# Index products of the next query tile, spread over all DSA steps of this one

**Profiler page.** How to read it: one execution, slowest core, us unless ns; L and a number is a source line. 1 busy time by engine, 2 the same in 40 slices (tenths; PEclk the granted TensorE clock), 3 DMA queues, 4 the chain that set the end, 5 groups by cost and what they waited for, 6 DMA issues and landing times.

```text
span 1748.9 us, 36232 instructions; the slowest of 8 cores (1734.7 to 1748.9 us)
## 1 busy us (share of the span) xinstructions
PE 1296.2 (74%) x10979; PEld 644.7 (37%) x11124; DVE 1215.6 (70%) x1911; ACT 1105.7 (63%) x1411; POOL 749.7 (43%) x854
## 2 busy tenths in 40 slices
PE   2566656666676778878787878787877878879896
PEld 1333333443333333333333333333433334334442
DVE  3555555532878788888787879797887978779600
ACT  3333333335555667777768686877778687687774
POOL 3345554357776575455353535353241531310201
PEclk9888888888787879888898899998998999777888
DMA  8434433341001110010101010101000000000001
GB/s 220 111 107 117 129 110 104 91 108 44 17 14 41 41 41 15 28 41 2 41 3 40 6 36 3 40 2 41 1 29 14 3 28 1 11 18 1 25 2 37
DMA packets 37607, 77.08 MB, mean 44 GB/s; under 512 B 6832, under 2 KB 16048, under 8 KB 37168
## 3 DMA queue, kind: packets, MB, share of 16 engines
q1 hardware_dynamic: 37424, 74.75, 14.7%
HBM read 66.34 MB, written 8.39 MB: 43 GB/s over the span
## 4 chain that ended last, share of the span: by engine, by line
PE 45%; ACT 17%; DVE 17%; issue 14%; POOL 4%; DMA 2%; DVEq 1%; ACTq 1%; POOLq 0%; SPq 0%
PE p_pp L601 24%; PE p_ff L601 11%; ACT s_ET L877 8%; PE p_oo L601 8%; DVE s_SC L1080 4%; PE p_ff L604 3%; DVE s_kbufa L1072 2%; ACT s_junk L877 2%; ACT s_xna L877 2%; DVE s_xna L1076 2%; POOL s_ktmpb L1408 1%; DVE s_junk L1254 1%; DMA s_wst<-w 1%; DMA s_rawT<-wK 1%; DVE s_SC L1072 1%
## 5 line engine op out<-in xcount | busy, mean ns | idle before, releaser
L877 ACT ACTIVATE s_ET<-p_pp 128x1024 bf16<-128x1024 f32 x644 | 650.5, 1024 | 140.5 <-PE p_oo L601 136.5
L1254 DVE TENSOR_SCALAR_CACHE_REDUCE s_junk<-s_SC,s_thr 128x512 uint8<-128x512 f32 (+14 forms) x165 | 429.9, 2605 | 20.0 <-DVE s_thr L1080 1.1
L601 PEld LDWEIGHTS p_oo<-s_Vaug,s_ET 128*128 128x128 bf16 x4960 | 235.0, 103 | 185.2 <-issue 129.7
L601 PE MATMUL p_oo<-s_Vaug,s_ET 128*128 128x65 bf16 x4960 | 278.6, 203 | 7.5 <-ACT s_OcmpA L877 5.6
L1080 DVE SCALAR_TENSOR_TENSOR s_SC<-s_junk,s_wi,s_SC 128x512 f32<-128x512 bf16 (+1 forms) x213 | 191.6, 899 | 72.1 <-ACT s_junk L877 54.3
L601 PE MATMUL p_pp<-s_QnT,s_KT 64*128 64x512 bf16 x696 | 148.7, 421 | 73.6 <-ACT s_ET L877 69.1
L877 ACT ACTIVATE s_junk<-p_ff 128x1024 bf16<-128x1024 f32 (+1 forms) x142 | 139.5, 982 | 80.3 <-DVE s_SC L1080 44.9
L601 PE MATMUL p_pp<-s_i,s_negd 128*128 128x512 bf16 x480 | 168.5, 425 | 12.7 <-issue 12.2
L601 PE MATMUL p_pp<-s_QdT,s_KT 64*128 64x512 bf16 x544 | 119.0, 427 | 59.4 <-ACT s_ET L877 51.8
L1386 POOL TENSOR_TENSOR s_ktmp2b<-s_kqi,s_csb 128x128 f32<-128x128 f32 x15 | 6.8, 456 | 356.2 <-ACT s_wi L877 354.1
L601 PE MATMUL p_ff<-s_wQb,s_hTb 128*128 128x512 bf16 (+1 forms) x596 | 148.2, 382 | 14.9 <-ACT s_hTb L877 9.1
(11 more groups left out here) (177 smaller groups left out, 2249.3 us busy)
## 6 DMA issues: line engine op xcount, KB each, us to landing
s_xta<-x_all SPq DMA_DIRECT2D x32, 512.0 KB, 5.6
s_wst<-wQ SPq DMA_DIRECT2D x32, 291.5 KB, 4.8
s_wst<-w SPq DMA_DIRECT2D x32, 256.0 KB, 4.7
s_xt<-x_own SPq DMA_DIRECT2D x16, 512.0 KB, 3.6
s_xr<-x_own SPq DMA_DIRECT2D x16, 512.0 KB, 3.7
y<-s_xr SPq DMA_DIRECT2D x16, 512.0 KB, 2.6
s_wst<-wO SPq DMA_DIRECT2D x16, 256.0 KB, 4.3
s_csa<-cs_all SPq DMA_DIRECT2D x32, 64.0 KB, 2.9
```

The source lines that it names most:

```text
L601: return e.matmul(out, lhsT=lhsT, rhs=rhs, start=start, stop=stop, skip_group_check=True)
L877: return e.activation(out=out, in_=in_, func=func, **kw)
L1254: e.tensor_scalar(out=junk8[:, 0:n], in0=SC[:, 0:n], scalar1=thr[:, 0:1], scalar2=None, op0=ALU.is_ge, op1=ALU.add, accum_out=thr[:, 1:2]) ...
```

**Timings so far.**

- measured: 1748.32 us median of 3 (1745.16 to 1753.99)
- profiled execution: 1750.27 us, span 1748.9 us on its slowest core (core 4)
- busy of core 4: TensorE 1296.2 (74%), VectorE 1215.6 (70%), ScalarE 1105.7 (63%), GpSimd 749.7 us (43%)
- granted TensorE clock of core 4, mean: 0.859
- search passes L1254: 165, 429.9 us
- exponentials and other `s_ET` writes: 644, 650.5 us, 1024 ns each
- Relu of index products: 142, 139.5 us, 982 ns each

**Computes.**

```python
def dsa_branch(q, k, v, qi, ki, wi):
    ...
    def one_block(i):                       # 128 queries
        ...
        logits = jnp.einsum('bthd,bsd->bths', qi_b, ki) * (IDX_DIM ** -0.5)
        score = jnp.einsum('bths,bth->bts', jax.nn.relu(logits), wi_b).astype(jnp.float32)
        score = jnp.where(key_pos[None, None, :] <= t[None, :, None], score, NEG)
        _, idx = lax.top_k(score, topk)     # topk = 256
        k_sel = k[b_ix, idx]
        v_sel = v[b_ix, idx]
        ...                                 # softmax over the 256 keys
```

**Change tried.** Tile i has n_ = 2i+2 DSA steps and 2*nchunks(i+1) index pieces (nchunks counts pieces of 512 keys), that is i+2 or i+3. Before, piece k stood behind DSA step k. Now it stands behind step k*n_/(2*nchunks(i+1)), rounded down. In tile 14 (30 steps, 16 pieces) the last piece moves from step 15 to step 28. The pieces that follow (`qT` and those behind it) start at max(at_, s0-4), so they move by up to some steps too. Order and content of the pieces are the same.

```diff
     at_ = d0
     if nxt_:
         for k_ in range(2 * nchunks(i_ + 1)):
-            at_ = min(d0 + k_, last_)
+            at_ = min(d0 + (k_ * n_) // (2 * nchunks(i_ + 1)), last_)
             put(at_, "idx", i_ + 1, k_ // 2, k_ % 2)
     at_ = min(max(at_, s0 - 4), last_)
```

**Forecast.** Two nearly tied chains, TensorE's steps and VectorE's scores, search and mask, were taken as the bound. Tile 14 adds 17 us, tiles 6 to 13 some 33, small tiles may return 5: 1793 us, range 1755 to 1825.

**Effect.** The kernel now needs 6.1% more time.

| | before | after |
|---|---|---|
| measured, median | 1751.15 us (4 runs, 1745.16 to 1768.0) | 1856.02 us (4 runs, 1851.23 to 1858.09) |
| ratio | | 1.0607, 95% interval 1.0564 to 1.065 |
| span of the profiled execution, slowest core | 1748.9 us | 1856.5 us (core 3; 1858.09 us measured) |
| busy TensorE, VectorE, ScalarE | 1296.2, 1215.6, 1105.7 us | 1323.6, 1212.5, 1099.9 us |
| granted TensorE clock of that core | 0.859 | 0.856 |

A forecast was written before the change was run, and what follows sets the result against it.

The forecast's parts named there:

- Two chains that nearly tie: Each query tile: TensorE's steps and VectorE's scores, search and mask end nearly together; mask 0.4 us ahead in tile 14.
- More steps up to the last index piece: Tile 14: the last index piece moves from step 15 to 28, so the bracket comes 59.5 us after the first product, not 42.4.
- A step costs more when pieces stand behind every second one: DSA steps: Relus wait for products queued behind attention products, so a pair takes 3.7 us instead of 3.3.
- The time from the first DSA product to the last index piece: Tile 14: 30 steps at 1.85 us take 55.5 us, two steps of lookahead included; bracket 17 us later.
- Small tiles give 5 us back: Small tiles, where VectorE's own work sets the scores: may give back 5 us.
- TensorE gains steps and loses them to the mask: TensorE's DSA steps: it gains steps without waiting for scores, but waits for the mask afterwards; no separate size given.
- The strongest way to the other side: DSA steps: pairs take 3.0 us, Relus hide, bracket no later, removed stalls leave 1738 us; chance of faster 0.07.

**Why the prediction had the right sign and too small a size.**

The main cause of the loss: the search for the next tile's key threshold (it opens with a reduction called the bracket and ends with the mask) can start only when the last index scores are there, and the change made them later, while the mask was already due just when TensorE needed it. In tile 14 the bracket started 64.8 us after the first DSA product instead of 42.4, the 70.4 us from bracket to mask stayed, and TensorE stood still for 23.55 us ahead of tile 15. Before the change that mask had been complete 0.4 us before the product that needs it, with no room to spare. Five search passes fewer took 80 us off the changed kernel and 15 us off the kernel before, which shows that the mask sets the time after the change and did so little before.

- **Two chains that nearly tie (right).** The prediction read that TensorE's steps and VectorE's mask end nearly together in each tile, with only 0 to 10 us of room. The trace after shows no room left in any tile from 3 on: TensorE waits 1.6 to 6.6 us for the mask at each, and 23.55 us at the last.
- **More steps up to the last index piece (right).** The prediction let the bracket move with the last piece, which goes from step 15 to step 28 in tile 14. With the pieces late but one behind each step, so that the lateness stays without the alternation, the kernel took 1800 us, 54 us above the kernel before.
- **A step costs more when pieces stand behind every second one (right in kind, close in size).** The prediction estimated 3.7 us for a step with a piece and one without, where the single steps before add up to 3.3 us; the trace after shows 3.79 at full clock. The reason is in the order of waits: the Relu waits 0.94 us for its products, and the exponential behind it in ScalarE's order waits with it. With the Relu read one step later, and nothing else moved, the pair took 2.72 us and the kernel 1784 instead of 1856 us. With the index products ahead of the value products the wait fell to 0.69 us, the pair to 3.55 us and the kernel to 1836 us.
- **The time from the first DSA product to the last index piece was too short (the step that failed).** The sum took 1.85 us for every step, regular steps at the full clock only, and put 17 us on tile 14, 33 us on tiles 6 to 13 together and minus 5 us on the small ones, 45 us in all. Measured, after taking off the room: 22, 77 and 8 us. In tile 14 the last index products came 60.7 us after the first DSA product in place of 55.5. Of the 5.2 us, 1.1 are the start: the first index products stood 4.8 us after the first DSA product (1614.99 to 1619.79), where two steps, 3.7 us, were counted. 2.5 us are the two pairs around the block-selection transpose, 9.88 us instead of 7.4. The rest is in the other steps (3.79 instead of 3.7 us a pair, and 4.1 us for the last). In tiles 6 to 13 the distance up to the bracket was 2.7 to 7.5 us longer than the count. Tile 7, with all of its pairs at a granted clock of 1.00, missed by 2.7 us; in tile 8, where two pairs at 0.65 and 0.50 took 4.86 and 4.85 us, it was 6.9 us. So the term mis-sized is the time up to the last index piece, and what it left out is the slow start, the interruption and the pairs at the lower clock.
- **Where the slow start comes from (not in the prediction).** It comes with the wait for the mask. Before, the first Relu of tile 14 started 4.7 us after the first DSA product, and after the change 5.4 us (in tiles 6 to 13 4.2 to 4.7 us before, 5.7 to 6.6 us after). With five search passes fewer and the change, so that no mask is waited for, it was 4.45 us in tile 14 (4.2 to 5.1 us in tiles 6 to 13). In the trace after, TensorE stood idle for 2.10 us before the first product of tile 14, and 1.4 us later the granted clock was 0.51 for 3.4 us. The interruption was in the kernel before too, where ScalarE waited 1.0 us for the first index products behind the transpose.
- **Small tiles give 5 us back (wrong).** They lost 8 us. Tiles 0 to 2 kept their distance from first product to bracket within 0.1 us, and tiles 3, 4, 5 and 6 went up by 2.3, 2.8, 5.7 and 9.9 us. In part the shift of the other pieces plays in: the last output product of tile 5 moved behind the next tile's first DSA product, and VectorE waited 3.4 us for it before it could start on the block selection of tile 6. Alone, with the index pieces as before, that shift costs little: 1750.5 us, 0.4% above the kernel before.
- **TensorE gains steps and loses them to the mask (right, but not the whole).** Its DSA steps, from the first DSA product to the first selected product, became 3 us shorter in sum over tiles 0 to 14 (from 513.8 to 511.0 us), and its waits for the mask grew from 10 to 80 us. What the prediction did not have: the selected, compressed and window steps of TensorE, without the waits for the mask, became some 43 us longer. With five search passes fewer in both kernels, so that no mask is waited for, this shows in the time: the changed kernel took 1776 us against 1730 us. Its DSA steps were 16 us shorter in sum, and the steps behind them 67 us longer, at a granted clock of 0.81 in place of 0.89. Why the clock was lower there stays open.

The strongest way to the other side in the prediction was pairs of 3.0 us, Relus that hide, and 1738 us. The kernel with the Relu read one step later has such pairs (2.72 us), and even that one stayed 2.0% above the kernel before (interval 1.3 to 2.7%). Faster steps do not make up for the last scores standing 13 steps later. What stays open is how the 105 us split exactly between lateness and slow pairs: the runs give 54 and 56 us with dense late pieces, and 38 and 72 us with the later Relu. Both kernels change the start of the same search, so the two shares need not agree.

**What to carry to other kernels.**

Before work is spread out, ask who consumes its last piece. If a long serial job starts only when the last piece is in, and its result is due at a fixed point, what the last piece comes later is lost once the room is used up; here the more even spread gave back 3 us of DSA steps and cost 70 us of waits. Compare the room of the consumer, tile by tile, with the steps added.

Putting a piece behind every second step instead of every step does not make a pair of steps cheaper by itself (3.79 us here, against 1.98 and 1.22 us for the two steps apart). In two engines with fixed orders, a reader that waits holds up everything queued behind it; look at whether it stands behind its producer by at least one full turn, and count the fixed interruptions of a stretch (transposes, hand-overs) and its pairs at the lower clock as well as its regular steps.

**What was not expected.**

- Three instructions of ScalarE of 1.02 us each in the pair ran in 2.72 us with no idle time between them: in the trace, the next one starts about 0.9 us after its predecessor. So a pair of steps of 3.79 us holds over 1 us in which ScalarE could have worked.
- The kernel before gained 15 us from a shorter search, though its trace names only 3.9 us of waiting for the mask. Counted by products that start 0.36 us after the mask, it was some 10 us. What brought the other 5 us is not shown.
- Moving index products ahead of value products that take 0.41 us in the rows shortened the wait by only 0.25 us.
- Most of the 46 us that the change costs once the mask is out of the way lies in the steps behind the DSA steps, where no index piece but the last stands, at a granted clock of 0.81 in place of 0.89.
